# A decoder layer on eight cores: the block choice in four parts, mask rows cleared one head earlier, cross-attention products moved by a step, outputs stored in pairs of rows

**Profiler page.** How to read it: one execution, slowest core, us unless ns; L and a number is a source line. 1 busy time by engine, 2 the same in 40 slices (tenths; PEclk the granted TensorE clock), 3 DMA queues, 4 the chain that set the end, 5 groups by cost and what they waited for, 6 DMA issues and landing times.

```text
span 2571.4 us, 58817 instructions; the slowest of 8 cores (2566.4 to 2571.4 us)
## 1 busy us (share of the span) xinstructions
PE 2505.0 (97%) x21116; PEld 1745.6 (68%) x21268; DVE 1464.2 (57%) x2390; ACT 1075.5 (42%) x2083; POOL 544.3 (21%) x543
## 2 busy tenths in 40 slices
PE   5999999999999999999999999999999999999997
PEld 3667777777777777777778766666666666644445
DVE  5867657886655444657888634566666666610002
ACT  5767664444455555565445514522222222200001
POOL 0013333330000000333331265400000100013233
PEclk9999999999999999999999999999999999999999
DMA  9956324351223222324436644834434544274444
GB/s 249 286 147 172 87 78 118 97 114 47 56 62 69 45 47 53 82 78 106 111 104 152 170 80 74 206 74 75 82 66 83 94 77 80 48 193 74 73 82 135
DMA packets 104123, 265.39 MB, mean 103 GB/s; under 512 B 12336, under 2 KB 36512, under 8 KB 103328
## 3 DMA queue, kind: packets, MB, share of 16 engines
q0 software_dynamic: 33696, 111.20, 24.9%
q1 hardware_dynamic: 68144, 146.66, 19.2%
q10 hardware_dynamic: 2000, 3.77, 0.5%
HBM read 346.71 MB, written 26.05 MB: 145 GB/s over the span
## 4 chain that ended last, share of the span: by engine, by line
PE 93%; DVE 2%; DMA 2%; issue 2%; ACT 1%; SPq 0%; POOL 0%; DVEq 0%; ACTq 0%; POOLq 0%
PE ps L1277 24%; PE ps L884 20%; PE ps L893 15%; PE ps L1314 10%; PE ps L1068 5%; PE ps L1038 5%; PE ps L1187 3%; PE ps L906 2%; PE ps L1330 1%; PE ps L1157 1%; PE ps L1176 1%; PE ps L1080 1%; DMA sb_xp<-xr 1%; PE ps L985 1%; PE ps L874 1%
## 5 line engine op out<-in xcount | busy, mean ns | idle before, releaser
L1742 DVE TENSOR_TENSOR sb_dacc<-sb_P,sb_dacc 128x516 f32<-128x516 bf16 x576 | 444.0, 771 | 209.3 <-ACT sb_P L1407 151.8
L893 PE MATMUL ps<-sb_wv,sb_x 128*128 128x128 bf16 x7168 | 448.9, 219 | 3.1 <-DMA sb_wv<-wh 1.5
L884 PE MATMUL ps<-sb_x,sb_wk 128*128 128x512 bf16 x1805 | 436.9, 379 | 6.8 <-DVE sb_VV L1789 0.6
L893 PEld LDWEIGHTS ps<-sb_wv,sb_x 128*128 128x128 bf16 x7168 | 423.3, 98 | 16.2 <-issue 4.5
L1277 PE MATMUL ps<-sb_xg,sb_wsb 128*128 128x344 bf16 x2496 | 365.6, 309 | 0.0
L1277 PEld LDWEIGHTS ps<-sb_xg,sb_wsb 128*128 128x128 bf16 x2496 | 244.2, 98 | 119.8
L884 PEld LDWEIGHTS ps<-sb_x,sb_wk 128*128 128x128 bf16 x1920 | 186.1, 97 | 173.4 <-issue 1.0
L1314 PE MATMUL ps<-sb_aT,sb_wd 128*128 128x512 bf16 x1207 | 264.6, 379 | 1.3
L1406 ACT ACTIVATE sb_P<-ps,sb_fb,sb_rS 128x258 bf16<-128x258 f32 x320 | 181.2, 566 | 166.1 <-PE ps L1038 136.2
L1068 PE MATMUL ps<-sb_P,sb_VV 128*128 128x258 bf16 (+1 forms) x1280 | 243.1, 271 | 6.2 <-DVE sb_P L1724 4.2
L1594 ACT ACTIVATE sb_y<-sb_t,sb_convb,sb_convw 128x1024 f32<-128x1024 f32 x88 | 109.2, 1241 | 326.9 <-DVE sb_t L1972 326.9
(11 more groups left out here) (210 smaller groups left out, 3149.7 us busy)
## 6 DMA issues: line engine op xcount, KB each, us to landing
sb_xp<-xr SPq DMA_DIRECT2D x64, 512.0 KB, 10.4
sb_cs<-csk_d SPq DMA_DIRECT2D x64, 512.0 KB, 3.6
sb_wsb<-wup POOLq DMA_DIRECT2D x52, 512.0 KB, 6.9
sb_wd<-wdn POOLq DMA_DIRECT2D x64, 352.0 KB, 5.6
sb_m<-mask_d SPq DMA_DIRECT2D x42, 258.0 KB, 3.7
sb_cs<-csq_d SPq DMA_DIRECT2D x32, 258.0 KB, 3.2
sb_hT<-xh SPq DMA_DIRECT2D x4, 2064.0 KB, 26.5
hres_d<-sb_hT SPq DMA_DIRECT2D x16, 516.0 KB, 18.6
```

The costliest lines, as they stand in the source:

```text
L884: ins = pe.matmul(ps[:, BANK[i], 0:n], lhsT=w[:, kc, :], rhs=src[:, kc, c0:c0 + n], start=(kc == 0), stop=(kc == KC - 1))
L893: ins = pe.matmul(ps[:, BANK[i], 128 * t:128 * t + 128], lhsT=src[:, kc, c0:c0 + 128], rhs=wvv[:, kc, :], start=(kc == 0), stop=(kc == KC ...
L1742: dve.tensor_tensor(out=dacc[:], in0=P[:], in1=dacc[:], op=ALU.add).then_inc(s_da, 1)
```

**Timings so far.**

| | before |
|---|---|
| median of 3 runs | 2578.06 us (2576.84 to 2580.71) |
| profiled execution, its own time | 2572.89 us |
| its span, slowest core | 2571.4 us (cores 2566.4 to 2571.4) |
| mean granted clock of TensorE | 0.995 to 0.996 |
| TensorE busy | 2505.0 us (97%) |
| VectorE busy | 1464.2 us (57%) |
| ScalarE busy | 1075.5 us (42%) |
| GpSimd busy | 544.3 us (21%) |
| chain that ended last | TensorE 93%, VectorE 2%, DMA 2%, issue 2%, ScalarE 1% |

**Reference program.**

```python
def moba_attention(q, k, v):
    # each query attends to its top-3 past blocks of 256 keys, and to its own block causally
    kmean = jnp.mean(kb.astype(jnp.float32), axis=3)
    gate = jnp.einsum('bhtd,bhnd->bhtn', q, kmean)
    gate = jnp.where(past[None, None], gate, NEG)
    _, top_idx = lax.top_k(gate, k_sel)
    ...
def reference(...):
    ...
    h = h + mixed @ w_o[l]                 # mixed: MoBA and forgetting heads
    h = h + cross_attention(rmsnorm(h, xattn_norm_g[l]), rmsnorm(mem, mem_norm_g[l]), w_cq[l], w_ckv[l], w_co[l])
    h = h + conv_ffn(rmsnorm(h, ffn_norm_g[l]), w_up[l], conv_w[l], conv_b[l], w_down[l])
    return rmsnorm(h, final_norm_g)
```

**Change tried.** Four parts. (1) The choice is cut into four: the addition and four MAX8 in the step of the gate products; five MAX8 and the comparison in the next; two products and maxima in the third; the mask values in the fourth. (2) The three clears of `m15` move from steps 4, 5, 6 of head 14 to steps 16, 20, 24 of head 13. (3) In cross attention the `wco` products are dealt out by a table, with two of the second column group left until after the last step, one query product put off by a step, and the sums of squares and their norms moved accordingly. (4) The stores of the outputs go in pairs of row tiles, 24 in place of 48, and four of the last piece's eight are issued by ScalarE.

```diff
+YACT = [1, 3, 5, 7]
+YSEEN = lambda rows, c: sum(r <= c for r in rows)
+COS = {4: (0, 1, 2, 3), 5: (4, 5, 6, 7), 6: (8, 9, 10, 11), 7: (12, 13, 14, 15), 8: (0, 1, 2), 9: (3, 4, 5, 6), 10: (7, 8, 9, 10), 11: (11, 12, 13)}
+Q2S = {i: (i // 4 + 1, i % 4) for i in range(7)}
+Q2S[8] = (2, 3)
...
     def pe_after():
...
-                if cg < 2:
-                    pe_q2(cg + 1, h)
-                if cg:
-                    for c in range(4 * h, 4 * h + 4):
-                        pe_co(cg - 1, c)
-                        if c >= 3:
-                            pe_sum2(cg - 1, c - 3)
+                if i in Q2S:
+                    pe_q2(*Q2S[i])
+                if i == 8:
+                    pe_sum2(0, 14)
+                    pe_sum2(0, 15)
+                for c in COS.get(i, ()):
+                    pe_co(cg - 1, c)
+                    if c >= 3:
+                        pe_sum2(cg - 1, c - 3)
...
-            if cg:
-                for c in range(13, 16):
-                    pe_sum2(cg - 1, c)
+                if i == 7:
+                    pe_sum2(0, 13)
+        for c in (14, 15):
+            pe_co(1, c)
+            pe_sum2(1, c - 3)
+        pe_sum2(1, 13)
         for c in range(16):
             pe_co(2, c)
+            if c < 2:
+                pe_sum2(1, 14 + c)
             if c >= 3:
                 pe_sum2(2, c - 3)
...
     def sp_after():
...
-            for c in range(16):
-                if c in YPOOL:
-                    sp.wait_ge(s_acc3, 14 + len(YPOOL) * k + YPOOL.index(c) + 1)
-                else:
-                    sp.wait_ge(s_y, len(YDVE) * k + YDVE.index(c) + 1)
-                sp.dma_start(out=y_d[c][:, lo:hi], in_=h3[c][:, lo:hi]).then_inc(s_yout, 16)
-        sp.wait_ge(s_yout, 16 * 48)
+            for j in range(8):
+                if k == 2 and j in YACT:
+                    continue
+                sp.wait_ge(s_acc3, 14 + len(YPOOL) * k + YSEEN(YPOOL, 2 * j + 1))
+                sp.wait_ge(s_y, len(YDVE) * k + YSEEN(YDVE, 2 * j + 1))
+                sp.dma_start(out=y_d[2 * j:2 * j + 2, :, lo:hi].rearrange("a p n -> p a n"), in_=h3pair[j][:, :, lo:hi]).then_inc(s_yout, 16)
+        sp.wait_ge(s_yout, 16 * 24)
...
     def act_up():
...
+        lo, hi = PIECES[2]
+        for j in YACT:
+            act.wait_ge(s_acc3, 14 + len(YPOOL) * 2 + YSEEN(YPOOL, 2 * j + 1))
+            act.wait_ge(s_y, len(YDVE) * 2 + YSEEN(YDVE, 2 * j + 1))
+            act.dma_start(out=y_d[2 * j:2 * j + 2, :, lo:hi].rearrange("a p n -> p a n"), in_=h3pair[j][:, :, lo:hi]).then_inc(s_yout, 16)
...
-    def dve_choose(p):
+    def dve_choose(p, part):
         m = MI[p]
+        if part == 1:
+            for t in range(4, 9):
+                dve.max(out=m8[:, t, :], in_=gm[:, t, :]).then_inc(s_m8, 1)
+            dve.wait_ge(s_m8, 9 * (m + 1))
+            dve.tensor_tensor(out=gm[:], in0=gm[:], in1=m8[:, :, 2:3].to_broadcast([128, 9, 16]), op=ALU.is_ge).then_inc(s_ge, 1)
+            return
+        if part == 2:
+            ...
+        if part == 3:
+            ...
...
-        for t in range(9):
+        for t in range(4):
             dve.max(out=m8[:, t, :], in_=gm[:, t, :]).then_inc(s_m8, 1)
...
     def dve_heads():
...
-                if p == NH - 2 and k in (4, 5, 6):
-                    dve.memset(m15[32 * (k - 3):32 * (k - 2), :], 0.0)
+                if p == NH - 3 and k in (16, 20, 24):
+                    dve.memset(m15[8 * k - 96:8 * k - 64, :], 0.0)
...
+                for h in G_AT:
+                    if G_AT[h] <= n < G_AT[h] + 4:
+                        dve_choose(h, n - G_AT[h])
```

More of the change, by code:

```diff
@@ L129 @@
 STARTS += UNITS
-WORK, RUNITS, PERM_AT, T_AT = {}, [], {}, {}
+WORK, RUNITS, PERM_AT, T_AT, G_AT = {}, [], {}, {}, {}
 _pend = None
@@ L151 @@
                         T_AT[u[0]] = n
+                    if u[1:] == ('G', 0):
+                        G_AT[u[0]] = n
         UNITS.append((h, kind, idx))
@@ L242 @@
 YDVE = [c for c in range(16) if c not in YPOOL]
-RING2 = [('q', 0, h) for h in range(4)]
[L246 to L251, removed]
+YACT = [1, 3, 5, 7]
[3 more added lines that the diff above has]
+Q2S[8] = (2, 3)
+RING2 = [('q', 0, h) for h in range(4)]
+for _i in range(12):
+    if _i in Q2S:
+        RING2.append(('q',) + Q2S[_i])
+    RING2 += [('c', _i // 4 - 1, c) for c in COS.get(_i, ())]
+RING2 += [('c', 1, 14), ('c', 1, 15)]
 RING2 += [('c', 2, c) for c in range(16)]
@@ L453, in build_program @@
     a3 = [aXg + 4096 * c for c in range(8)] + [aK1 + 4096 * c for c in range(4)] + [aQ, aQ + 4128, aCs, aCs + 4128]
-    h3 = [over("h3_%d" % c, [128, 1024], F32, a3[c]) for c in range(16)]
+    h3pair = [over("h3p_%d" % j, [128, 2, 1024 if j < 6 else 1032], F32, a3[2 * j]) for j in range(8)]
+    h3 = [h3pair[c // 2][:, c % 2, 0:1024] for c in range(16)]
     sq3 = [over("sq3_%d" % i, [128, 1024], F32, aX + 90368 + 4096 * i) for i in range(2)]
@@ L1566, in act_after @@
                 act.activation(out=P2[i % 2][:], in_=ps[:, 0:2, 0:CW], func=AF.Exp, scale=SCALE).then_inc(s_p2, 1)
-                if cg:
-                    for c in range(4 * h, 4 * h + 4):
-                        act_co(cg - 1, c)
+                if i == 8:
+                    act_rstd2(0)
+                for c in COS.get(i, ()):
+                    act_co(cg - 1, c)
                 act.wait_ge(s_o2, i + 1)
@@ L1575, in act_after @@
                 act.activation(out=rec2[i % 2][:], in_=rec2[i % 2][:], func=AF.Exp, scale=-1.0).then_inc(s_rec2, 1)
-            if cg:
-                act_rstd2(cg - 1)
+        act_co(1, 14)
+        act_co(1, 15)
         act.wait_ge(s_r2, R2NO[('q', 2, 3)] + 1)
@@ L1580, in act_after @@
             act_co(2, c)
+            if c == 2:
+                act_rstd2(1)
             if c % 2:
@@ L1645, in dve_ksum @@
                 dve.tensor_reduce(out=ksumb[MI[h] % 2][:, 2 * idx:2 * idx + 2], in_=rope_dst(h, kind, idx).rearrange("p (b k) -> p b k", k=256), axis=AX.X, op=ALU.add).then_inc(s_ksumb, 1)
-    def dve_choose(p):
+    def dve_choose(p, part):
         m = MI[p]
+        if part == 1:
[5 more added lines that the diff above has]
+        if part == 2:
+            dve.wait_ge(s_ge, 3 * m + 1)
+            dve.tensor_tensor(out=flat(gm[:]), in0=flat(gm[:]), in1=past01[:], op=ALU.mult).then_inc(s_ge, 1)
+            dve.wait_ge(s_ge, 3 * m + 2)
+            dve.tensor_tensor(out=flat(gm[:]), in0=flat(gm[:]), in1=own01[:], op=ALU.max).then_inc(s_ge, 1)
+            return
+        if part == 3:
+            dve.wait_ge(s_ge, 3 * m + 3)
+            dve.tensor_scalar(out=maskv[:, :, 0:16], in0=gm[:], scalar1=-1.0 if p < NH - 1 else -NEGM, scalar2=0.0 if p < NH - 1 else NEGM, op0=ALU.mult, op1=ALU.add).then_inc(s_maskv, 1)
+            return
         i = UNO[(p, 'G', 0)]
@@ L1869, in dve_heads @@
                         dve_rot(pr)
-                    if kind == 'G':
-                        dve_choose(h)
-                    elif kind == 'T':
+                    if kind == 'T':
                         dve_maskT(h, i)
@@ L1945, in dve_after @@
                 dve_o2(i - 1)
[L1946 to L1952, removed]
+            if i in Q2S:
+                dve_q2(*Q2S[i])
+            for c in COS.get(i, ()):
+                dve_co(cg - 1, c)
+                if h and c == COS[i][1]:
+                    dve_o2(i - 1)
+        dve_co(1, 14)
         dve_o2(11)
+        dve_co(1, 15)
         dve.wait_ge(s_xg2, 16)
```

**Effect.** Change in run time: -0.27%.

The changed kernel takes 2574.15 us (median of 17 runs) against 2580.71 us of the kernel before in the same sessions (also 17). The ratio is 0.9973, with a 95% interval of 0.9965 to 0.9981: 7.0 us shorter (2580.71 x 0.0027), between 4.9 and 9.0. In some executions of either kernel the cores of one die show a lower granted clock and take some per cent longer; the medians include these executions, all comparisons leave them out.

What follows compares the result with a forecast made beforehand. The prediction took TensorE to bound the kernel, busy 2505.0 of 2571.4 us, so gains come from its gaps and the stores behind it. It summed 2.5 + 1.0 + 2.0 + 2.0 = 7.5 us, giving 2570.6 us, in 2565 to 2577.

Steps and rivals of the forecast that it cites:

- the new order of cross attention: Cross attention, TensorE busy 52.99 of 57.00 us: products fill waits for o2T at column group ends, short gaps remain; 2.0 us.
- the clears of the mask rows in head 14: 1352 to 1364 us: three clears of 0.92 us stand in the chain; one head sooner VectorE should have slack; 2.5 us.
- The choice in four parts: 1384 to 1395 us, TensorE idle 2.15 us: splitting the choice moves part of the delay to the next steps; 1.0 us.
- the strongest way to the other side: Transposes wait 1 to 2 us for the choice's last part in eight heads, clock falls: 12 us, about 2583; slower 0.05.
- most heads gain nothing: Choice in the seven other heads: the first, at 368 us, left no such gap (4.95 us busy in 5.00); nothing.
- The stores: Tail, 28 SyncE stores in 14.03 us: half the issues on two queues removes that limit; 2.0 of 2.2 us.

**Why the prediction was right in its sum and not in its terms.**

The forecast was 7.5 us shorter, 2570.6 us; measured are 7.0 us (4.9 to 9.0) and 2574.15 us, in the range of 2565 to 2577. The direction and the size were right, and so were three of the four places. The kernel before was forecast from its first three runs (2578.06 us) and took 2580.71 over 17, which is most of the distance between 2570.6 and 2574.15. That the sum is so near is partly luck: one term was too small, the other three too large, and the traces account for 5.0 to 5.5 us.

The main cause of the gain is the new order of cross attention. Forecast as 2.0 us, it is 3.1: the stage takes 78.0 us in place of 81.1 in every core, taken alone it made the kernel 3.6 us shorter (ratio 0.9986, 0.9975 to 0.9998), and with it undone the rest of the change could not be told from the kernel before (0.9996, 0.9984 to 1.0008). The forecast took the 4.0 us of TensorE idle in that stretch and left half of it to the short gaps between products. Only 1.3 us of idle time are left, because the waits for the squares (0.7 us) went as well, and 0.4 us more are in the products themselves: the first four behind a wait take 0.76 us, others 0.58. The single best move is the 2.33 us query product put off by one step, to where TensorE had nothing to do while the last head's output passed through two ScalarE operations and one of VectorE: with that product a step earlier, and the rest of the new order kept, the stage took 79.9 us, so it is worth 1.9.

The step that failed is the clears of the mask rows in head 14, "I count 2.5 us". They did hold TensorE: of its 2.8 us idle around them 2.2 go when they are moved, in every core. But these 2.2 us come back elsewhere. With only the clears put back, heads 13 and 14 together took 151.5 us against 151.25 in the changed kernel (151.1 in the mean of the four kernels that have both moves), and the whole kernel's ratio was 0.9978 against 0.9973, the same within the intervals: the move is worth 0.1 to 0.4 us. What the forecast missed is the next wait in the same chain. VectorE comes sooner to steps that need mask rows from a load, and that load, issued 3.7 us sooner, takes 8.3 us in place of 4.4 in the mean and lands no sooner. Three weight loads of 512 KB are under way beside it for longer; that they slow it is the likely cause, and no run tried it. On one core it took 10.85 us, VectorE stood 4.5 us and TensorE 2.6, and the granted clock fell to half, the 1.2 GHz level, for 3.4 us right behind it. By core VectorE's wait was 0 to 5.1 us; head 14 took 60.8 us at best and 67.5 at worst, so that the mean hardly gained. The row was there before: the chain of waits already had a mask load of 6.62 us a few steps later. Part of the 2.2 us also only moved to head 13, which now holds the clears and takes 0.7 us more, 1.2 with the choice split.

The choice in four parts was counted at 1.0 us. With the clears left in head 14 it takes 1.2 us off heads 13 and 14 (152.7 to 151.5) and adds 0.5 to head 4, in all cores alike: 0.7 net. Head 3 has the same new wait of 0.6 us in every core and is 0.5 us longer in the mean (88.0 against 87.5 us), in a scatter by core of 86.7 to 91.1 us, so the net may be only 0.2. This is the loss named as the strongest way to the other side, the transposes that wait for the last part: 0.6 us in each of two heads, and 0.8 to 1.2 us in a third, head 13 when it also has the clears. It was priced at 1.5 us in each of eight heads; it came in three, 2.0 to 2.3 us in all, and the clock did not fall with it. That the new parts stay on the same busy VectorE was right, as was that most heads gain nothing.

The stores were counted at 2.0 us and are worth 1.0 in the span: from the last product to the end it is 12.3 us on the mean core with pairs and 13.3 without, and another 0.3 us goes outside the span. The mechanism was as stated. The term took nearly all of 2.2 us that full use of the DMA engines would leave; their share rose only from 0.77 to 0.90 on the same core (252 to 295 GB/s), and the last piece's bytes can't start before its last norm ends. No run shows what the second queue adds to the pairs: an issue took about 0.4 us for 128 KB and for 256 KB, so by estimate the pairs alone halve the 14.0 us of 28 issues.

The Trainium skill, in "DMA: Bandwidth & Descriptors" under "Issuing engines are not separate DMA queues", says that issuing on several engines saves only the sequencer's time for the issue, usually small beside the transfer. For one store the trace agrees on the size: 0.40 us to issue, 1.8 us or more until it has landed. In a row on one queue these short times were the limit all the same, 28 issues in 14.0 us.

The means add up to 5.2 us: 3.1 for cross attention, 1.0 for the tail, 1.1 for the heads (1.6 off heads 13 and 14 in the kernels with both moves, less 0.5 in head 4). The 0.3 us outside the span make it 5.5, and head 3 takes off up to 0.5. The experiments bear this sum out: averaged over the cores and over the runs compared, the span was 3.2 us shorter than before with the new order of cross attention alone (3.1 by the stages), 4.4 with the clears put back (4.7), 4.3 with the choice in one piece (4.2), and 1.6 with the old order of cross attention (2.1). Only with single stores does it fall short, 2.5 (4.2), and there two of six runs stood 8 and 17 us above the others. The other 1.5 to 2 us of the 7.0 are within the interval, whose near end is 4.9; no run shows where they would come from. That the slowest core gained more than the mean core does not explain them: it stood 5.7 us above the mean in the changed kernel (13 runs), and 5.2 and 4.3 in the kernel before (23 and 12 runs in the later sessions).

**What to carry to other kernels.**

Where one engine is 97% busy, price a change by that engine's idle time in each stage, then follow the chain one step further: ask what the next instruction after the removed one will wait for, above all a DMA load. When the faster engine also triggers that load sooner, ask what else is then in flight, as the load may land no sooner. A work item that has slack, like the 2.33 us query product, is worth most in the gap where a dependency passes through two other engines. On several cores read each stage core by core, counted from an event and not from the start of the span: stages that agree to 0.2 us show a gain that neither the total nor one span can, and a stage that gains in some cores and loses in others shows it only in the mean.

**What the runs showed of the hardware.**

- A mask load of 258 KB, which landed in 4.7 us in the median on that core, took 10.85 us beside loads of 512 and 1032 KB. Over 40 cores such a load issued 15.3 us into head 14 took 8.3 us in the mean; over 24 cores, issued at 19.0 us, it took 4.4.
- SyncE took about 0.4 us to issue a store, whether of 128 KB or of 256 KB, and 0.49 us from one issue of 128 KB to the next.
- In the kernel before, a granted clock at half for 3.4 us came in six of eight cores at the same place, starting between 1385.7 and 1390.7 us, beside stalls of TensorE of at most 2.2 us each: in 1384 to 1395 it was busy 8.40 to 10.32 of 11 us in these six. In the other two it was busy 8.87 and 8.90 us, with the same stall of 2.1 us, and the clock stayed. In the changed kernel, where that stall is 0.9 us or less, the clock did not fall there in any core.
- Head 1 took 82.9 to 94.1 us in cores of otherwise equal work, and the longest cases had the clock at half near 258 us.
